# Block turns on VectorE in place of transposed joins, no first growth product, and column-grouped gate projections in a hybrid encoder block

**Trace summary.** The page is one execution under the profiler, slowest core; times in us unless marked ns, Lnnn a source line. Parts: engine busy times, 40 slices in busy tenths (PEclk is TensorE's granted clock), DMA queues, the critical chain, the costliest instruction groups (busy, mean ns, idle before and its releaser), DMA issues.

```text
span 338.6 us, 6516 instructions; the slowest of 8 cores (334.9 to 338.6 us)
## 1 busy us (share of the span) xinstructions
PE 299.6 (88%) x2842; PEld 185.6 (55%) x2842; DVE 127.9 (38%) x272; ACT 103.2 (30%) x229; POOL 20.3 (6%) x26
## 2 busy tenths in 40 slices
PE   0479999959999899999889899969799999999773
PEld 0459998859999564744636455634333333333222
DVE  0894658687864524314322733132201000000222
ACT  2941479805624222461502122320011111000141
POOL 0670003000000100000310000000000000000000
PEclk9998999978999999999969999989888888888685
DMA  7999030030030399977930799999999999999900
GB/s 158 312 340 335 17 127 1 2 124 2 2 128 2 105 301 320 342 274 237 292 129 0 253 296 322 340 341 308 316 320 331 324 343 343 350 345 350 327 5 31
DMA packets 13195, 74.43 MB, mean 220 GB/s; under 512 B 1264, under 2 KB 3952, under 8 KB 4720
## 3 DMA queue, kind: packets, MB, share of 16 engines
q1 hardware_dynamic: 13168, 74.03, 65.7%
HBM read 73.77 MB, written 0.26 MB: 219 GB/s over the span
## 4 chain that ended last, share of the span: by engine, by line
PE 75%; DVE 12%; ACT 6%; issue 3%; DMA 2%; SPq 0%; DVEq 0%; ACTq 0%
PE dense L1003 38%; PE extra L785 10%; PE dense L717 4%; DVE n_lo L1344 3%; PE dense L718 3%; PE dense L719 3%; PE extra L858 3%; DMA xn<-x_in 2%; PE extra L902 2%; PE dense L1044 2%; PE dense L1019 2%; PE extra L832 1%; PE extra L730 1%; PE extra L892 1%; DVE a_wide L1571 1%
## 5 line engine op out<-in xcount | busy, mean ns | idle before, releaser
L717 PE MATMUL dense<-n_hi,kv_hi 128*128 128x264 f32 x128 | 42.5, 332 | 15.8 <-DVE kv_lo L551 13.2
L718 PE MATMUL dense<-n_lo,kv_hi 128*128 128x264 f32 x128 | 38.4, 300 | 0.0
L719 PE MATMUL dense<-n_hi,kv_lo 128*128 128x264 f32 x128 | 38.3, 299 | 0.0
L717 PEld LDWEIGHTS dense<-n_hi,kv_hi 128*128 128x128 f32 x128 | 26.0, 203 | 18.1 <-DVE kv_lo L551 13.8
L1003 PE MATMUL dense<-ring_b,k_t 128*64 128x512 f32 x80 | 27.6, 737 | 1.0 <-issue 1.0
L718 PEld LDWEIGHTS dense<-n_lo,kv_hi 128*128 128x128 f32 x128 | 26.3, 205 | 0.3 <-issue 0.2
L719 PEld LDWEIGHTS dense<-n_hi,kv_lo 128*128 128x128 f32 x128 | 26.1, 204 | 0.0
L1003 PE MATMUL dense<-ring_a,k_t 128*64 128x512 f32 x72 | 22.2, 699 | 1.0 <-issue 1.0
L1003 PE MATMUL dense<-ring_b,k_tok 128*64 128x512 f32 x56 | 21.6, 700 | 0.0
L1003 PE MATMUL dense<-ring_a,n_own 128*64 128x512 f32 x72 | 20.9, 613 | 0.0
L1003 PE MATMUL dense<-ring_b,n_own 128*64 128x512 f32 x72 | 20.6, 611 | 0.0
(11 more groups left out here) (307 smaller groups left out, 499.3 us busy)
## 6 DMA issues: line engine op xcount, KB each, us to landing
ring_b<-stream SPq DMA_DIRECT2D x29, 1024.0 KB, 13.4
ring_a<-stream SPq DMA_DIRECT2D x28, 1024.0 KB, 13.1
ring_c<-stream SPq DMA_DIRECT2D x6, 1024.0 KB, 10.2
a_wide<-stream SPq DMA_DIRECT2D x3, 1024.0 KB, 14.6
xn<-x_in SPq DMA_DIRECT2D x4, 528.0 KB, 9.7
ring_a<-stream SPq DMA_DIRECT2D x2, 512.0 KB, 9.5
masks<-masks_in SPq DMA_DIRECT2D x1, 800.0 KB, 12.0
h_t<-x_own SPq DMA_DIRECT2D x1, 256.0 KB, 12.7
```

The costliest lines, as they stand in the source:

```text
L717: mm(o, kv_hi[:, i % 2, w], n_hi[:, k, t], start=first_k, stop=False)
L718: mm(o, kv_hi[:, i % 2, w], n_lo[:, k, t], start=False, stop=False)
L719: last = mm(o, kv_lo[:, i % 2, w], n_hi[:, k, t], start=False, stop=last_k)
```

**Timings so far.**

| what | value |
|---|---|
| median of 3 runs | 342.51 us (341.85 to 342.52) |
| the profiled execution's own time | 340.41 us |
| its span on the slowest core (core 1) | 338.6 us (all cores 334.9 to 338.6) |
| busy share: TensorE / weight loads / VectorE / ScalarE | 88% / 55% / 38% / 30% |
| chain that ended last, by engine | PE 75%, DVE 12%, ACT 6%, issue 3%, DMA 2% |
| bytes moved by the queues | 74.43 MB, mean 220 GB/s |
| mean granted clock of TensorE by core | 0.904 to 0.963 |

**Task.**

```python
n = rms_norm(h, g_mix[i])
proj = n @ w_in[i]                       # (1, 512, 1024) @ (1024, 5648)
(b_a, c_a, x_a, qkv, z, beta_f, beta_b, alpha_f, alpha_b,
 gate_a, gate_dn) = jnp.split(proj, _split_points(), axis=-1)
...
# gated_delta_rule, chunks of 64, 4 heads, once per direction
decay = jnp.exp(jnp.where(tri, g[..., :, None] - g[..., None, :], -jnp.inf))
kb = k * beta[..., None]
a = jnp.where(strict, jnp.einsum('bhncd,bhnjd->bhncj', kb, k) * decay, 0.0)
eye = jnp.eye(CHUNK, dtype=jnp.float32)
t_inv = lax.linalg.triangular_solve(eye + a, jnp.broadcast_to(eye, a.shape),
                                    left_side=True, lower=True, unit_diagonal=True)
u = t_inv @ vb
w = t_inv @ (kb * jnp.exp(g)[..., None])
```

**Modification.** The transpose XT is no longer made by a product: VectorE turns X in 32x32 blocks, and ScalarE widens it from the turned tile. X after the first level is no longer a product with an identity; VectorE forms XT = I + (folded mask) and turns it. Each join is one product per set where it was two. The gate projections swap their operands: the 16 weight columns are stationary, the 512 positions move, and four depths go to four groups of 32 columns side by side; ScalarE copies the four partial sums out, and a product with an identity of 32 rows repeated four times adds them and puts positions on rows. The schedule moves: the gates' first step stands six units earlier, a tile's scaling (kv_norm) is split off its convolution, twelve units of fill stand ahead of the first grow where there were four, and the fill after a step of the inverse is 2 units for group 0 and 1 for group 1, where it was 2 for both.

```diff
--- before.py
+++ after.py
@@ -168,15 +168,15 @@
 def project(i):
 
     units = [("kv", i, k) for k in range(KD)]
-    ahead = [("split", i + 1)] if 0 < i < KV_TILES - 1 else []
+    ahead = [("split", i + 1)] if 0 < i < KV_TILES - 1 and i != H + 1 else []
     early = [("tokens", i - 2)] if i >= H + 2 else []
     late = [("tokens", i - 1)] if 2 < i <= H else []
-    return [*units[:2], *ahead, *early, *units[2:7], *late, *units[7:], ("kv_conv", i)]
-
-
-
-
-START_FILL, INVERSE_FILL, MAPS_FILL, SCAN_FILL = 4, 2, 1, 2
+    return [*units[:2], *ahead, *early, *units[2:7], *late, *units[7:], ("kv_norm", i), ("kv_conv", i)]
+
+
+
+
+START_FILL, INVERSE_FILL, MAPS_FILL, SCAN_FILL = 12, (2, 1), 1, 2
 OWN_MAPS = NB
 MAPS_AT = {0: 0, OWN_MAPS: 1, 1: 2, 2: 3, 3: 4}
@@ -185,16 +185,16 @@
 
     s = [("squares", 0), ("split", 0), ("squares", 1), ("squares", 2), ("squares", 3), ("split", 1)]
 
-    beside = {1: {1: [("sums",)], 5: [("norm",), ("kv_conv", 0), ("own_norm",)], 7: [("small", 0), ("small", 1)]},
-              2: {k: [("small", k + 2)] for k in range(KD - 2)},
-              3: {1: [("make_ident32",)], 3: [("tokens", 0)], 5: [("tokens", 1)], 7: [("spread", 0), ("spread", 1), ("gate_sums",)]},
+    beside = {1: {1: [("sums",), ("make_ident32",)], 5: [("norm",), ("kv_norm", 0), ("kv_conv", 0), ("own_norm",)], 7: [("small", 0), ("small", 1)]},
+              2: {1: [("small_sum",), ("gates_in",)]},
+              3: {3: [("tokens", 0)], 5: [("tokens", 1)], 7: [("spread", 0), ("spread", 1), ("gate_sums",)]},
               4: {1: [("decay", 0), ("decay", 1)]}}
     for i in range(H):
         steps = project(i)
         if i == 0:
-            steps.pop()
+            del steps[-2:]
         if i == 2:
-            steps[-1:] = [("gates_in",), ("kv_conv", i), ("log_decays",)]
+            steps[-2:] = [("kv_norm", i), ("kv_conv", i), ("log_decays",)]
         for st in steps:
             s.append(st)
             if st[:2] == ("kv", i):
@@ -224,24 +224,27 @@
         while st in dense:
             s.append(dense.pop(0))
 
-    upto(("kv", H, KD - 2))
     upto(("tokens", H - 1))
-    s += [("kk", 0), ("kk", 1), ("key_factors",), ("make_k", 0), ("make_k", 1), ("seed",), ("level", 1)]
+    s += [("kk", 0), ("kk", 1)]
+    upto(("kv", H, KD - 1))
+    s += [("key_factors",), ("make_k", 0), ("make_k", 1)]
+    upto(("kv_norm", H))
+    s += [("split", H + 2), ("seed",), ("level", 1), ("first_inverse",), ("key_lengths",)]
     fill(START_FILL)
-    for l in range(GROW):
-        for what in ("grow", "join") if l else ("grow",):
+    for l in range(1, GROW):
+        for what in ("grow", "join"):
             for g in range(GROUPS):
                 s.append((what, g, l))
-                fill(INVERSE_FILL)
-            if what == "grow" and l:
+                fill(INVERSE_FILL[g])
+            if what == "grow":
                 s.append(("level", l + 1))
-            if what == "grow" and l < 2:
-                s += [("scan_columns",)] if l else [("first_inverse",), ("key_lengths",)]
+                if l == 1:
+                    s.append(("scan_columns",))
     s.append(("decayed_keys",))
     for what in ("cross", "cross2"):
         for g in range(GROUPS):
             s.append((what, g))
-            fill(INVERSE_FILL)
+            fill(INVERSE_FILL[g])
     upto(("tokens", KV_TILES - 1))
     upto(("finish", job_at("q") + 1))
     for step in (("maps", 0), ("maps", OWN_MAPS), ("maps", 1), ("own_qk",), ("rows",), ("maps", 2), ("own_q",),
...
@@ -720,18 +723,26 @@
                 if last_k:
                     last.then_inc(kv_s, 1)
 
-            def small(k):
+            def small(r):
 
                 pe.wait_ge(w16_s, 1)
-                pe.wait_ge(x_in_s[k // 2], 16)
+                pe.wait_ge(x_in_s[2 * r], 16)
+                pe.wait_ge(x_in_s[2 * r + 1], 16)
+                for t in range(4):
+                    k = 4 * r + t
+                    own = xn[:, k, :].rearrange("p (c n) -> p c n", n=CW)[:, :, 1:1 + C]
+                    last = mm(extra[quarter(t), 0, :].rearrange("p (c n) -> p c n", n=C),
+                              cols[:, C_W16 + k * 16:C_W16 + k * 16 + Q], own, start=r == 0, stop=r == 1)
+                if r == 1:
+                    last.then_inc(spart_s, 1)
+
+            def small_sum():
+
+                pe.wait_ge(scopy_s, 1)
+                pe.wait_ge(ident32_s, 1)
                 for b in range(NB):
-                    for e in range(2):
-                        at = (2 * b + e) * CW + 1
-                        last = mm(extra[half(e), 0, b * 16:(b + 1) * 16], xn[:, k, at:at + C],
-                                  cols[:, C_W16 + k * 16:C_W16 + (k + 1) * 16], start=k + b == 0,
-                                  stop=k == KD - 1 and b == NB - 1)
-                if k == KD - 1:
-                    last.then_inc(ba_s, 1)
+                    last = mm(extra[:, 1, C + b * 16:C + (b + 1) * 16], junk[:, b, :], ident32[:, 0:16], start=True, stop=True)
+                last.then_inc(ba_s, 1)
 
             def tokens(i):
@@ -789,29 +800,14 @@
                 return lambda rows, i: m[rows, g * GS + i, :]
 
             def grow(g, l):
-                if l == 0:
-                    pe.wait_ge(seed_s, 1)
-                    pe.wait_ge(ident32_s, 1)
-                    chunks(g, g, sets_of(n_wide[0], g), lambda rows, i: ident32[rows, :]).then_inc(gap_s[g], 1)
-                    return
                 pe.wait_ge(n_s, l)
                 pe.wait_ge(x_s[g], l)
                 chunks(g, g, sets_of(n_wide[l % 2], g), sets_of(x_c, g)).then_inc(gap_s[g], 1)
 
             def join(g, l):
                 pe.wait_ge(gev_s[g], l)
-                if l == 1:
-                    pe.wait_ge(seed_s, 3)
-                    pe.wait_ge(kcopy_s, H)
-                else:
-                    pe.wait_ge(xt_s[g], l - 1)
+                pe.wait_ge(tri_s[g], l)
                 chunks(g, g, sets_of(tri_x, g), sets_of(g_c, g)).then_inc(join_s[g], 1)
-                pe.wait_ge(gwide_s[g], l)
-                if g == 1:
-                    pe.wait_ge(xt_s[0], l)
-                elif l > 1:
-                    pe.wait_ge(xt_s[1], l - 1)
-                chunks(g, 2, lambda rows, i: g_wide[g][rows, i, :], sets_of(xt_c, g)).then_inc(join_s[g], 1)
 
             def cross(g):
                 pe.wait_ge(n_s, GROW)
...
@@ -1136,6 +1133,11 @@
                     A(junk[:, b, :], k_tok[:, b, i, :], ACT.Square, accum_out=k_sq[:, b * H + i:b * H + i + 1])\
                         .then_inc(ksq_s, 1)
 
+            def small_sum():
+
+                act.wait_ge(spart_s, 1)
+                A(junk[:], extra[:, 0, :].rearrange("p (b n) -> p b n", b=NB), ACT.Copy).then_inc(scopy_s, 1)
+
             def gates_in():
                 act.wait_ge(cols_in_s, 16)
                 A(tiny[:, 5, 0:8], small_cols(C_ALOG, 8), ACT.Exp).then_inc(aexp_s, 1)
@@ -1160,18 +1162,29 @@
                 A(flat(a_t[:, g]), bank(g, GH), ACT.Exp).then_inc(dexp_s, 1)
 
             def join(g, l):
-                act.wait_ge(join_s[g], 2 * l - 1)
+                act.wait_ge(join_s[g], l)
                 A(of_group(x_c, g), compact_bank(g), ACT.Copy).then_inc(x_s[g], 1)
-                act.wait_ge(join_s[g], 2 * l)
+                widen(g, l + 1)
+
+            def widen(g, l):
+
+                if l == 1:
+                    act.wait_ge(seed_s, 1)
+                else:
+                    act.wait_ge(xt_s[g], l - 1)
                 for h in range(2):
-                    A(of_group(tri_x, g)[:, :, quarter(h)], compact_bank(2), ACT.Copy, scale=in_half[h])
-                A(of_group(xt_c, g), compact_bank(2), ACT.Copy).then_inc(xt_s[g], 1)
+                    last = A(of_group(tri_x, g)[:, :, quarter(h)], of_group(xt_c, g), ACT.Copy, scale=in_half[h])
+                last.then_inc(tri_s[g], 1)
+
+            def first_inverse():
+                for g in range(GROUPS):
+                    widen(g, 1)
 
             def decayed_keys():
 
                 act.wait_ge(scol_s, 1)
                 act.wait_ge(kcopy_s, H)
-                act.wait_ge(join_s[1], 2 * (GROW - 1))
+                act.wait_ge(join_s[1], GROW - 1)
                 for b in range(NB):
                     for h in range(H):
                         last = A(k_run[:, b, h, :], k_tok[:, b, h, :], ACT.Copy, scale=run[:, 2, b, h:h + 1])
...
@@ -1367,9 +1380,11 @@
                                                   ALU.mult, ALU.mult)
                 last.then_inc(nown_s, 1)
 
-            def kv_conv(i):
+            def kv_norm(i):
                 dve.wait_ge(kv_s, i + 1)
                 V.tensor_tensor(in_banks(kv_normed(i)), kv_psum(i), in_banks(rs[:, 0, :]), ALU.mult).then_inc(kvn_s, 1)
+
+            def kv_conv(i):
                 dve.wait_ge(tap_s, i + 1)
                 c = conv_chunks(i)
                 link(V.scalar_tensor_tensor(c, kv_chunks(i, 0), conv_tap(i, 0), c, ALU.mult, ALU.add))
@@ -1391,7 +1406,7 @@
 
```

(78 more changed lines are left out.)

**Effect.** Slower: a run takes 3.2% more time than it did.

The changed kernel took 354.12 us (median; 353.6 to 360.45), the kernel before 342.51 us in the same comparison. The ratio is 1.032, 95% interval 1.023 to 1.042: slower by 3.2%, where 327 us were forecast. The profiled execution took 354.58 us, its slowest core (core 5) spans 352.8 us.

What follows compares the result with a forecast made beforehand. TensorE was taken to set the pace where the change acts, with 20 us leaving its path; 7.6 us of later transfers were half absorbed by slack. Gain 16 us by transfers, 18 by TensorE: 327 us, between 321 and 334.

Steps and rivals of the forecast that it cites:

- the sum of the gate partials: Gate projections: a small sum after two rounds replacing eight pieces of 0.57 us, 2.2 us less in all.
- The strongest rival: Tail: transfers start no earlier and bind it, 7.6 us less the slack added, 346 us; slower given 0.04.
- The wait ahead of the first growth product: Ahead of the first grow: twelve units cover VectorE's chain, so 3.4 us wait and some 1.3 us at low clock go.
- The joins: Inverse: eight joins lose the second product, 9.6 us together; per level 5 us of chain against some 9.5 of TensorE.
- the two windows from 80 to 170 us: Exceptions to full TensorE: the wait before the first growth product, 0.64 of 4 us busy, then 6 us at 0.58.
- The gate products: Gate projections: eight pieces of 0.57 us become two rounds like the 1.00 us halo piece and a small sum.
- The transfers at the end: Tail: transfers start earlier as projection slots come free earlier; by the transfers the gain is 16 us.
- five units: Before the maps: new fills take five units fewer, leaving about 2.5 slabs more for the unpaused transfer stretch, 7.6 us.
- the late part: Stretch of unpaused transfers to the end: 7.6 us added, some 4 us of slack absorbing half.

Runs made afterwards that it cites:

- the sum late: The changed kernel with the sum of the gate partials and the gates' first step behind the third tile's last unit; 332.15 us, ratio 0.974.
- the gates' part alone: The kernel before with only the change's four-group gate projections, copy and sum in their early place, inverse as before; 361.73 us against 343.18.

**Why the prediction was wrong.**

**The main cause.** The forecast was 327 us and the changed kernel took 354 against 342.5. The loss comes from one position in ScalarE's queue: the copy of the gate partials stands behind the convolution of the second projection tile. The partials were ready at 34.5 us and were copied at 40.0 us, and TensorE idled 4.5 us for them, ahead of the sum. Behind this wait the granted clock of TensorE went from 1.00 (2.4 GHz) to 0.50 (1.2 GHz), back to 1.00, and from about 50 us to 210 us it was 0.81 or less. With that one copy put ahead of the convolution and nothing else changed (the repaired kernel, below), the kernel took 329.2 us against 342.9 for the kernel before beside it, a ratio of 0.963 (0.954 to 0.973): 25 us better than the changed kernel. The two were not timed beside each other, but the kernel before was within 1 us in both comparisons.

**The step that failed.** The forecast put the sum of the gate partials at a few tenths of a us, with no wait ahead of it, and the clock behind it at nothing. Measured were 4.5 us of wait, 1.9 us of work at 0.50 (1.06 at the full clock), and a clock of 0.81 for some 160 us.

**How the 25 us are made up.** Most of it is the clock. In executions of the changed kernel in which some cores kept the higher clock, cores with a mean of 0.93 to 0.96 took 328 to 334 us, and beside them cores with 0.85 to 0.87 took 347 to 352 us, with the same instructions: some 18 us. Not all of it need be the 0.81: in the profiled executions seven of eight cores of the changed kernel also had a long stretch at 0.50 near 150 us (at least 12 us of work on the slowest core, 352.8 us; the one core without it took 343.4), against one core of the repaired kernel, near 140 us. The idle stretch and the cold clock right behind it cost less: with the sum late, 332.2 us, and with a wait of 4.9 us put back into that kernel alone, 337.9 us, so 5.8 us. These two sizes come from different kernels; together they make about 24 of the 25 us. The changed kernel's own spared cores agree: they took 328 to 334 us, where the cores of the repaired kernel took 318 to 329.

**What the forecast had not looked at.** It counted the new sum as a small product and did not ask when its input would be ready. It had the schedule in the diff: the sum stands behind the second unit of the third tile, and ScalarE walks the same list, in which the second tile's convolution stands ahead. The Trainium skill (TensorE: Matmul & The Clock Gate, "Architectural detail") says that ScalarE and VectorE take their queues strictly first in, first out. The trace agrees: ScalarE waited twice for VectorE, 1.58 and 1.60 us, with the ready copy behind.

**The strongest rival named was another one.** The forecast put its slower side, 346 us, on a tail bound by transfers that start no earlier. The measured loss arose ahead of it: the output step that ends the scan began at 219.6 us before and at 232.9 us in the changed kernel, and from there to the end of the span it was 119.0 and 119.9 us.

**The wait ahead of the first growth product.** The forecast said that twelve units of fill cover VectorE's chain, so that 3.4 us of wait and 1.3 us of cold clock go. This step failed too. The turn of the fifth tile stands within these twelve units and needs that tile's convolution, which the new order puts behind the inverse's first step on VectorE and ScalarE: a wait of 6.8 us, 7.9 us where the clock was full. The cold clock did not go either: in the repaired kernel it was at 0.50 from about 82 to 88 us. There the first grow of the inverse began at 86.0 us, where the same level's grow stood at 81.8 before. With the sum late, moving the convolution ahead turned the wait into two of 3.7 and 3.8 us and gained nothing that could be measured (330.9 against 332.2 us, with overlapping intervals).

**The joins.** That each join loses a product and that TensorE still sets the pace was right; the level was put too short. In the repaired kernel the first three levels of the inverse took 10.4, 10.7 and 12.7 us, 9.5 forecast, against 14.6, 14.6 and 17.8 before; the block turns on VectorE took 0.45 us each. In the changed kernel itself the first level took 12.1 us, most of it at 0.81. The forecast also named the idle stretch at 70 to 74 us and the cold one behind it as the two windows from 80 to 170 us in which TensorE was not full; they lie ahead of these. The two in that range are 110 to 120 us (8.75 of 10) and 160 to 170 us (8.43 of 10).

**The gate products.** 1.93 us for all eight depths, forecast as two rounds of 1.00. Right. With the sum at the full clock the two took 3.0 us, where the eight pieces before took 4.5: 1.5 us less, 2.2 forecast.

**The transfers at the end.** Right in kind. In the repaired kernel the output step that ends the scan began at 209.7 us, 9.9 us earlier than before, with five projection or dense units more still to do, and from there to the end it took 118.8 us, as before, although the clock late was 1.00 and had been 0.81. The chain that ended last holds 35 us of transfer there, so the transfers, not TensorE, set that part's length.

**Luck in the repaired kernel's 329.** That it comes within 2.2 us of the forecast does not confirm the sum. The forecast took 18 to 19 us off the part up to the dense layers and moved five units out of it besides; measured were 9.9 us. It made the late part some 4 us longer; measured was no change. And the profiled spans of the slowest cores differ by 10.1 us (338.6 and 328.5), the medians by 13.7.

**What stays open.** What sets off the 0.81 is only bounded, and with one and the same program it falls on some pairs of cores and not on others. A pair with a mean clock under 0.89 came in 11 of 16 cases in the four executions of the changed kernel, in 18 of 28 with the gates' part alone, in none of 16 in the repaired kernel, and in 4 of 184 in the 46 executions of the kernel before that ran beside the experiments. In the profiled execution of the gates' part alone all eight cores had the wait of 4.5 us and the early sum, and six were back at 1.00 from 52 us on. So the two together make it likely and do not force it. None of these brought it about by itself: the column groups (332 us, no core), an idle stretch with small products between the units behind it (353 us, but at 0.50, not 0.81), an idle stretch of 4.2 us with plain projection units behind (345 us), column groups with an idle stretch of 4.9 us and a late sum (338 us), an idle stretch of 7.9 us at the fifth tile's turn (in the repaired kernel too), the early sum without the stretch of 4.5 us (329 us, with one of 2.5 us a little later). Why those two, whether the work that the early gates put on VectorE and ScalarE at the same moment counts, or whether the stretch must fall on one moment in many cores, was not tried, and most of these kernels ran four times only.

**What to carry to other kernels.**

When a product is replaced by product, copy and second product, look up the copy's place in the copying engine's own queue: the second product can't run before everything that stands ahead of the copy is done. Fill units cover a wait only if none of them needs the engines that are being waited for. An idle stretch of TensorE ahead of a long stretch bound by it should be priced with the clock behind it, here 4.2 to 4.9 us of waiting cost from 3 to 10 us with the cold clock behind it, and some 18 more where 0.81 followed; and a whole-chip kernel is read core by core before a mechanism is blamed.

**What the runs showed of the hardware.**

- The clock of 0.81 comes by pairs of cores: with the gates' part alone cores 0 and 1 had it from 52 us while cores 2 and 3 of the same die were at 1.00, and in all 29 cases in that kernel and the changed one both cores of the pair had a mean clock under 0.89. The Trainium skill (TensorE: Matmul & The Clock Gate, "Seeing it yourself") tells of a peak-current limit that takes a whole die to 13/16, which is 0.8125. The level agrees with these rows; that it takes the whole die does not, and here the measurement decides.
- It lasted: from about 50 us to 210 us in the changed kernel, into the scan, and in the kernel before from about 238 us almost to the end on six cores. There it cost little: these six cores took 336.8 to 338.6 us, cores 2 and 3 at 1.00 took 336.9 and 334.9, and from 280 to 300 us the transfers ran at 342 to 347 GB/s on both kinds.
- The cold clock after nearly the same wait lasted very differently: some 12 us of work at 0.50 behind 4.4 us of waiting where the small gate products stood between the projection units, 6.1 us behind 4.9 us of waiting where they did not. Whether the small products are the reason was not tried by itself.
